# Moving the blends, the weight copies, the casts and the cache copies of a two-layer hybrid decoder step

### What does this kernel compute?

```python
# D_MODEL=1024, D_FF=4096, 2 layers, prompt 4 x 4096 tokens, 128 sample streams x 4 tokens
def trunk(x, ...):
    for l in range(DEPTH):
        h = rms_norm(x, attn_norm[l])
        mix, nk, nv, ns = mixer(h, ...)      # proj = h @ w_in[l] (1024 x 2816), then
                                             # window attention (128) and an HGRN2 recurrence
        x = x + einsum('ble,ed->bld', mix, w_o[l])
        h = rms_norm(x, mlp_norm[l])
        u = square(relu(einsum('bld,df->blf', h, w_up[l])))
        x = x + einsum('blf,fd->bld', u, w_down[l])
    return rms_norm(x, final_norm), ...
# new_cache_k/v = concatenate([cache, new keys/values])[:, -WINDOW:]
```

### What was edited?

- **Blends.** Before, the VectorE blend of tile k+1 stood in the `LX` step, which is planned ahead of `F(k)`, right after the load of tile k+1 is issued. Now it is a step `BLEND` at the start of the tile's own `F`. The GpSimd scaling by `mB` in part 3 likewise leaves `LX` for a step `XS`, placed behind the preceding tile's `F`.
- **Projection weights** of layers 1 and 2: before, GpSimd loaded `w_in` and `w_o` as float32 with a cast to bf16 at the change of layer, waiting for the second-last load each time. Now they are cast ahead into bf16 copies in DRAM (`w_ib`, `w_ob`), and SyncE's queue copies those into SBUF. At the first sample tile the six copies are spread over its loop.
- **Casts.** 32 before, one per MLP pass of groups 1 to 4; 48 now, two per pass of groups 2 to 4.
- **Cache copies** (`CKC`) go from the start of a sample tile to tile 4 of parts 1 and 3.

```diff
+CASTS = ([('in', 1, i) for i in range(6)] + [('o', 1, i) for i in range(2)]
+         + [(w, 1, p) for p in range(NPASS) for w in ('up', 'dn')]
+         + [('in', 2, i) for i in (3, 4, 1, 0, 2, 5)] + [('o', 2, i) for i in range(2)]
+         + [(w, 2, p) for p in range(NPASS) for w in ('up', 'dn')])
...
             add('SJ3', t, j=j)
             yield 1
+            if j % 2 and j > 2 and late_win:
+                l, gi = late_win.pop(0)
+                add('WIN', None, l=l, order=[gi], prior=list(win_proj))
...
-            if t['smp']:
-                add('CKC', t)
+            if t['i'] == 4 and t['part'] in (1, 3):
+                add('CKC', None, sl=t['part'] // 2)
+            scale_x(k)
+            if t['blend'] == 'dve':
+                add('BLEND', t)
+
+        def scale_x(k):
+            if k in loaded and k not in scaled and tiles[k]['part'] == 3 and not tiles[k]['smp']:
+                scaled.add(k)
+                add('XS', tiles[k])
 
         def Fg(k):
             yield from start_F(k)
             if not tiles[k]['smp']:
                 want_x(k + 1)
             yield from F(tiles[k])
+            if k + 1 < n:
+                scale_x(k + 1)
...
-                add('WIN', None, l=tiles[k + 1]['l'], order=list(order), prior=list(win_proj))
+                if tiles[k]['smp']:
+                    late_win.extend((tiles[k + 1]['l'], gi) for gi in order)
+                else:
+                    add('WIN', None, l=tiles[k + 1]['l'], order=list(order), prior=list(win_proj))
...
-                        if 1 <= gi < 5:
+                        for _ in range(2 if 2 <= gi <= 4 else 0):
                             cast = n_use.get('cast', 0)
-                            if cast < 2 * 2 * NPASS:
+                            if cast < len(CASTS):
...
VectorE:
-                    elif t['blend'] == 'dve':
+                elif kd_ == 'BLEND':
...
                     e.scalar_tensor_tensor(out=xt[:], in0=X[3][:], scalar=mA, in1=xt[:], op0=ALU.mult, op1=ALU.add).then_inc(x_bl.h, x_bl.up(t['k']))
...
GpSimd:
-                elif kd_ == 'WIN':
-                    load_w_in(s['l'], s['order'], s['prior'])
-                elif kd_ == 'WO':
-                    p = s['prior']
-                    en.wait_ge(bb_full, (0, p['w1']))
-                    load_w_o(s['l'])
...
-                    elif t['part'] == 3:
+                elif kd_ == 'XS':
...
                         e.tensor_scalar(out=xt[:], in0=xt[:], scalar1=mB, scalar2=None, op0=ALU.mult).then_inc(x_sc.h, x_sc.up(t['k']))
...
SyncE:
+                elif kd_ == 'WIN':
+                    for gi in s['order']:
+                        n = CASTS.index(('in', s['l'], gi))
+                        en.wait_ge(fb_full, s['prior'][gi])
+                        en.wait_ge(w_cast[n % 2], n)
+                        c0, c1 = WGRP[gi]
+                        e.dma_start(out=w_in_sb[:, :, c0:c1], in_=w_ib[s['l'] - 1][gi]).then_inc(win_hw[gi].h, win_hw[gi].up(s['l'], 16))
+                elif kd_ == 'WO':
+                    en.wait_ge(bb_full, (0, s['prior']['w1']))
+                    for hf in range(2):
+                        n = CASTS.index(('o', s['l'], hf))
+                        en.wait_ge(w_cast[n % 2], n)
+                        e.dma_start(out=w_o_sb[:, hf * 4:hf * 4 + 4, :], in_=w_ob[s['l'] - 1][hf]).then_inc(wo_hw[hf].h, wo_hw[hf].up(s['l'], 16))
```

More of the change, by code:

```diff
@@ L152, in plan @@
     loaded = set()
+    scaled = set()
     win_proj = [None] * 6
@@ L155, in plan @@
     h2_last = [None]
+    late_win = []
     def F(t):
@@ L534, in mlp @@
                         load_u(0, up_last.get(state['q'] - 1))
-                        if 1 <= gi < 5:
+                        for _ in range(2 if 2 <= gi <= 4 else 0):
                             cast = n_use.get('cast', 0)
-                            if cast < 2 * 2 * NPASS:
+                            if cast < len(CASTS):
                                 use('cast')
-                                add('CAST', None, n=cast, l=1 + cast // (2 * NPASS), p=cast % (2 * NPASS) // 2, down=cast % 2)
+                                add('CAST', None, n=cast, what=CASTS[cast])
                     nu, nd = len(ups), len(downs)
@@ L673, in build_program @@
     w_db = [[dscr("w_db%d_%d" % (l, p_), [128, 4, D], BF16) for p_ in range(NPASS)] for l in range(3)]
+    w_ib = [[dscr("w_ib%d_%d" % (l, gi), [128, 8, c1 - c0], BF16) for gi, (c0, c1) in enumerate(WGRP)] for l in range(1, 3)]
+    w_ob = [[dscr("w_ob%d_%d" % (l, hf), [128, 4, D], BF16) for hf in range(2)] for l in range(1, 3)]
     hp = dscr("hp", [(NA + 2 * NM + 2) * 128, D], BF16)
@@ L766, in build_program @@
         wu_st, wd_st, w_cast = sigs('wu_st', 3), sigs('wd_st', 2), sigs('w_cast', 2)
+        win_hw, wo_hw = sigs('win_hw', 6), sigs('wo_hw', 2)
         wu_hw, wd_hw = sigs('wu_hw', 3), sigs('wd_hw', 2)
@@ L845, in project @@
                 en.wait_ge(fb_done[fb % 2], fb - 2)
-                en.wait_ge(win_ld[gi], t['l'])
+                en.wait_ge((win_hw if t['l'] else win_ld)[gi], t['l'])
                 for kc in range(8):
@@ L969, in pe_program @@
                             en.wait_ge(bb_done[0], t['oa'])
-                            en.wait_ge(wo_ld[0], t['l'])
+                            en.wait_ge((wo_hw if t['l'] else wo_ld)[0], t['l'])
                         if kc == 4:
                             en.wait_ge(bb_done[1], t['om'])
-                            en.wait_ge(wo_ld[1], t['l'])
+                            en.wait_ge((wo_hw if t['l'] else wo_ld)[1], t['l'])
                         ins = e.matmul(BB[b_][:], lhsT=mixT[:, kc, :], rhs=w_o_sb[:, kc, half * 512:(half + 1) * 512], start=(kc == 0), stop=(kc == 7))
@@ L1514, in dve_program @@
                         e.memset(xt[64:128, :], 0.0).then_inc(x_ms.h, x_ms.up(t['k']))
-                    elif t['blend'] == 'dve':
[L1516 to L1522, removed]
+                elif kd_ == 'BLEND':
+                    xt = xtile(t)
+                    en.wait_ge(x3_ld, t['k'])
+                    en.wait_ge(c_rest, 'all')
+                    if t['part'] == 3:
+                        en.wait_ge(x_sc, t['k'])
+                    else:
+                        en.wait_ge(x_ld[t['xs']], t['k'])
+                    e.scalar_tensor_tensor(out=xt[:], in0=X[3][:], scalar=mA, in1=xt[:], op0=ALU.mult, op1=ALU.add).then_inc(x_bl.h, x_bl.up(t['k']))
                 elif kd_ == 'FIN':
@@ L1641, in pool_program @@
                 elif kd_ == 'CAST':
-                    n, l, p_ = s['n'], s['l'], s['p']
+                    n, (what, l, i) = s['n'], s['what']
                     if n >= 2:
                         en.wait_ge(w_cast[n % 2], n - 2)
-                    if s['down']:
-                        dst, src = w_db[l][p_], w_dn[l][p_ * 512:(p_ + 1) * 512, :].rearrange("(k p) n -> p k n", p=128)
-                        e.dma_start(out=dst, in_=src).then_inc(w_cast[n % 2].h, w_cast[n % 2].up(n, 16))
-                    else:
-                        for h in range(2):
-                            c0 = (2 * p_ + h) * 256
-                            e.dma_start(out=w_ub[l][2 * p_ + h], in_=w_up[l][:, c0:c0 + 256].rearrange("(k p) n -> p k n", p=128)).then_inc(w_cast[n % 2].h, w_cast[n % 2].up(n, 16))
+                    if what == 'in':
+                        c0, c1 = WGRP[i]
+                        parts = [(w_ib[l - 1][i], w_in[l][:, c0:c1])]
+                    elif what == 'o':
+                        parts = [(w_ob[l - 1][i], w_o[l][i * 512:(i + 1) * 512, :])]
+                    elif what == 'dn':
+                        parts = [(w_db[l][i], w_dn[l][i * 512:(i + 1) * 512, :])]
+                    else:
+                        parts = [(w_ub[l][2 * i + h], w_up[l][:, (2 * i + h) * 256:(2 * i + h + 1) * 256]) for h in range(2)]
+                    for dst, src in parts:
+                        e.dma_start(out=dst, in_=src.rearrange("(k p) n -> p k n", p=128)).then_inc(w_cast[n % 2].h, w_cast[n % 2].up(n, 16))
                 elif kd_ == 'P1':
@@ L1866, in sp_program @@
                 elif kd_ == 'CKC':
-                    sl = t['sl']
+                    sl = s['sl']
                     e.dma_start(out=nk_s[sl, :, 0:124, :], in_=ck[sl, :, 4:128, :]).then_inc(o_ck.h, o_ck.up('all', 16))
@@ L1915, in sp_program @@
                         else:
-                            n = ((l - 1) * NPASS + p_) * 2
+                            n = CASTS.index(('up', l, p_))
                             en.wait_ge(w_cast[n % 2], n)
@@ L1931, in sp_program @@
                             else:
-                                n = ((l - 1) * NPASS + p_) * 2 + 1
+                                n = CASTS.index(('dn', l, p_))
                                 en.wait_ge(w_cast[n % 2], n)
```

### What did one profiled run look like?

How to read it: one execution, slowest core, us unless ns; L and a number is a source line. 1 busy time by engine, 2 the same in 40 slices (tenths; PEclk the granted TensorE clock), 3 DMA queues, 4 the chain that set the end, 5 groups by cost and what they waited for, 6 DMA issues and landing times.

```text
span 3376.5 us, 52501 instructions; the slowest of 8 cores (3333.0 to 3376.5 us)
## 1 busy us (share of the span) xinstructions
PE 2650.7 (79%) x15889; PEld 1441.6 (43%) x15889; DVE 1453.2 (43%) x3129; ACT 1323.4 (39%) x3276; POOL 819.7 (24%) x1286
## 2 busy tenths in 40 slices
PE   1667598799999849397888787989886656889698
PEld 0334355355554424144444443545443323444354
DVE  0234245355544426244444443444453223446555
ACT  1433254455445413144444442444344433443312
POOL 2322122222323210032322221222332332321000
PEclk7888799899999969698889898999997778899899
DMA  9269756634464597933334246262232211135622
GB/s 163 47 139 208 184 129 145 165 91 107 107 165 105 112 145 166 209 83 93 79 99 140 99 94 153 82 197 94 82 100 100 69 50 66 41 96 141 197 98 93
DMA packets 255407, 399.67 MB, mean 118 GB/s; under 512 B 72752, under 2 KB 176352, under 8 KB 245856
## 3 DMA queue, kind: packets, MB, share of 16 engines
q1 hardware_dynamic: 157104, 320.02, 29.7%
q0 software_dynamic: 98032, 76.29, 17.3%
HBM read 370.96 MB, written 127.66 MB: 148 GB/s over the span
## 4 chain that ended last, share of the span: by engine, by line
PE 53%; DMA 17%; ACT 10%; issue 8%; DVE 6%; POOL 5%; SPq 2%; ACTq 0%; DVEq 0%; POOLq 0%
PE FB L850 13%; PE MB L1061 13%; PE MB L1069 13%; PE BB L974 5%; DMA w_in_sb<-w_in 4%; DMA X<-x 3%; PE BB L916 2%; DMA wu<-w_up 2%; DMA hTm<-hp 2%; ACT h2r L1079 1%; PE BB L942 1%; PE BB L941 1%; DVE KC L1394 1%; DMA x<-xacc 1%; POOL ft L1689 1%
## 5 line engine op out<-in xcount | busy, mean ns | idle before, releaser
L1061 PE MATMUL MB<-hTm,wu 128*128 128x384 bf16 (+3 forms) x4608 | 741.1, 307 | 171.9 <-DMA hTm<-hp 126.6
L1069 PE MATMUL MB<-wd,uT 128*128 128x512 bf16 x2880 | 764.4, 394 | 49.3 <-DVE uT L1539 33.8
L850 PE MATMUL FB<-w_in_sb,hT 128*128 128x512 bf16 (+1 forms) x2504 | 601.4, 387 | 5.8 <-DVE hT L1356 3.5
L1061 PEld LDWEIGHTS MB<-hTm,wu 128*128 128x128 bf16 x4608 | 427.2, 101 | 411.9 <-issue 215.8
L1545 DVE TENSOR_TENSOR xacc<-MB,xacc 128x512 f32<-128x512 f32 x720 | 490.6, 687 | 199.7 <-PE MB L1069 196.0
L1314 ACT ACTIVATE uT<-MB 128x384 bf16<-128x384 f32 (+3 forms) x576 | 244.1, 426 | 790.0 <-PE MB L1061 788.3
L1539 DVE TENSOR_TENSOR uT<-uT 128x384 bf16<-128x384 bf16 (+3 forms) x576 | 249.7, 435 | 685.9 <-ACT uT L1314 684.1
L1069 PEld LDWEIGHTS MB<-wd,uT 128*128 128x128 bf16 x2880 | 273.0, 101 | 328.0 <-issue 108.9
L850 PEld LDWEIGHTS FB<-w_in_sb,hT 128*128 128x128 bf16 x2504 | 252.8, 103 | 273.1 <-issue 67.3
L1094 ACT ACTIVATE ft<-FB,sstat 128x512 f32<-128x512 f32 x135 | 92.7, 687 | 404.9 <-PE FB L850 404.5
L916 PE MATMUL BB<-tq,KC 128*32 128x32 bf16 (+3 forms) x688 | 84.1, 209 | 182.8 <-DVE KC L1394 182.6
(11 more groups left out here) (204 smaller groups left out, 3432.4 us busy)
## 6 DMA issues: line engine op xcount, KB each, us to landing
wu<-w_ub SPq DMA_DIRECT2D x128, 512.0 KB, 4.0
wd<-w_db SPq DMA_DIRECT2D x64, 1024.0 KB, 5.9
X<-x SPq DMA_DIRECT2D x53, 512.0 KB, 5.3
xp<-X SPq DMA_DIRECT2D x45, 512.0 KB, 4.0
xacc<-xp SPq DMA_DIRECT2D x43, 512.0 KB, 5.3
x<-xacc SPq DMA_DIRECT2D x32, 512.0 KB, 4.2
w_ub<-w_up POOLq DMA_DIRECT2D x32, 512.0 KB, 11.6
w_db<-w_dn POOLq DMA_DIRECT2D x16, 1024.0 KB, 10.4
```

What stands on the lines that cost most here:

```text
L850: ins = e.matmul(FB[fb % 2][:, 0:c1 - c0], lhsT=hT[:, kc, :], rhs=w_in_sb[:, kc, c0:c1], start=(kc == 0), stop=(kc == 7))
L1061: ins = e.matmul(MB[m % 3][:, 0:ntok], lhsT=wu[:, kc, f0:f0 + 128], rhs=hTm[:, kc, s['c0']:s['c0'] + ntok], start=(kc == 0), stop=(kc == 7))
L1069: ins = e.matmul(MB[m % 3][0:np_, :], lhsT=uT[s['ui']][:, fc, s['off']:s['off'] + np_], rhs=wd[:, fc, half * 512:(half + 1) * 512], start= ...
```

### How long did it take before?

| | before |
|---|---|
| time, median of 3 runs | 3379.27 us (3369.78 to 3557.95) |
| the profiled execution | 3377.57 us; span of its slowest core 3376.5 us |
| spans of the 8 cores | 3333.0 to 3376.5 us |
| granted TensorE clock of the cores (1 is full) | 0.892 to 0.900 |
| busy share PE, DVE, ACT, POOL | 79%, 43%, 39%, 24% |

### What happened to the run time?

Change in run time: -4.0%.

| | before | after |
|---|---|---|
| time, median | 3380.5 us (4 runs) | 3245.01 us (4 runs) |
| ratio after to before | | 0.9595, 95% interval 0.9543 to 0.9646 |
| span of the profiled execution's slowest core | 3376.5 us | 3230.6 us |
| PE busy | 2650.7 us (79%) | 2627.9 us (81%) |
| granted clock of the cores | 0.892 to 0.900 | 0.915 to 0.921 |

One of the four runs on each side fell into a slower state of the chip (3557.95 and 3507.42 us, with a lower clock on one half of it); the ratio is that of the other runs.

What follows compares the result with a forecast made beforehand. The prediction took VectorE's blend, waiting for a load only just issued, to set the pace in parts 1 and 3, not TensorE. It summed 3379 - 140 - 40 - 5 + 20 = 3214, rounded to 3215 us, between 3140 and 3290.

Steps and rivals of the forecast that it cites:

- 140 of the 171 us gained: Parts 1 and 3: of VectorE's 171.1 us idle ahead of its 21 blends, 140 were counted as gained by moving them.
- the blend's own 1.28 us stays on the path: At the head of each blend's own tile: the load gets a whole tile to land, the blend's 1.28 us remains.
- 40 of the 77: Projection weights in the chain at the first sample tile and change to K tiles: 77 us together, 40 counted as gained.
- the chain's 46 us at the first sample tile: First sample tile: projection weights stand in the chain of waits for 29.50 + 16.97 us, part of the 77 us.
- The cache copies: 5.: Sample tiles: the cache copies leave them, counted as 5 us gained.
- Casts crowd part 0: 20.: Part 0, PE busy 558 of 620 us: 16 more casts and three groups for all 48 crowd it; 20 us charged.
- the terms add up: Whole kernel: gains and charge were simply summed, 3379 - 140 - 40 - 5 + 20 = 3214 us.
- The way to slower: Groups 2 to 4: paired casts hold up weight stream or GpSimd, 11 us per pass, 264 us lost, 3458 us; slower: 0.03.

### Why was the prediction right, and which terms were off?

The prediction was 3215 us, between 3140 and 3290; measured were 3245.01 us against 3380.5, a ratio of 0.9595 (0.9543 to 0.9646). The direction and the range held. The main cause was named rightly: **the kernel is faster because VectorE no longer stops at the blend for a load that was only just issued.** With the blends (and the scaling ahead of them) alone moved, the kernel took 0.9715 (0.9606 to 0.9824) of the time before; with everything else of the change alone, 1.0023 (0.9982 to 1.0064). PE's idle time ahead of the first matmul behind the blend fell from 182.8 to 54.5 us.

The size owes something to luck: the gains were put 50 us too high (32 for the blends, 13 for the weights, 5 for the cache copies), and the 20 us charged for casts in part 0 did not come, so that the sum is off by 30 us only.

Point by point; the stretches are medians of the 8 cores, in one run of each kernel:

- **"140 of the 171 us gained" from the blends.** With the blends alone moved, the time to the end of the second sample tile fell by 107.8 us. Three parts were sized too high. First, 43.7 us of the 171 belonged to two blends, one at the end of the first sample tile and one right behind it. That tile got 29 us shorter and the next one 23 us longer, a net of 6: the MLP now waits there for the sample tile's row to come back from DRAM, 45.3 us with the blends alone moved and 26.9 before, and the DMA engines are busy for 0.94 of that sample tile (0.88 before). Second, "the blend's own 1.28 us stays on the path" was too little: the blend of tile k+1 had been done a whole tile early, and now ScalarE's statistics and TensorE's transposes follow it directly. The transposes' wait rose from 35.1 to 84.7 us over the run. With the blend planned one step earlier, that wait went, and 18.0 us came back in parts 1 and 3. Third, VectorE had waited 75.8 us for GpSimd's scaling of part 3's inputs, 69.2 of them in the last 10 tiles of that part, and those tiles got 55.6 us shorter. Only in the 9 tiles of part 1 did the whole wait come back: it had been 46.6 us, and they got 47.3 shorter. In the changed kernel that is 46.1, of which about 12.3 us is not the wait itself but TensorE's higher clock.
- **"40 of the 77" from the projection weights.** Beside the moved blends they gave 27 us: 20.2 at the last tile of part 1 and 7.3 in the K tiles. The step that failed was to read the chain's 46 us at the first sample tile as a price: with weights, casts and cache copies moved and the blends left, that tile took 211.8 us and not 203.5. What the halved bytes saved there went elsewhere, to the casts at least in part: in the changed kernel with fewer casts beside that tile it took 150.7 us and not 173.3. At the change of layer the trace puts the gain on GpSimd: its state step had stood behind the loads, and TensorE had waited 19.3 us for it. What the halved bytes alone would have given there, no run shows.
- **"The cache copies: 5."** The second sample tile took 131.2 us in every kernel. The first took 174.3 us with the blends alone moved, the cache copies still in it, and 173.3 in the changed kernel. They gave nothing that can be told from zero.
- **"Casts crowd part 0: 20."** Part 0 didn't grow (1189.8 before, 1183.7 after, where runs differ by more). The three groups that now carry the casts reach beyond it: on the profiled core part 0 has 26 casts and had 21, the first sample tile 8 and had 4, part 1 14 and had 7. The casts weigh on the first sample tile instead: with 4 of them there and not 8, it and the next tile took 34 us less.
- **That the terms add up.** They don't. Blends alone (107.8 us won) and the rest alone (13.5 us lost) make 94.3 us; both together won 141.5. Of the difference, 16 us is in part 1, 7 in part 3 and 7 at the first sample tile and the tile behind it; some 15 us is in part 0, where runs differ by as much. While VectorE still waited for the blends' loads, copies put beside those loads cost 17.4 us in part 1 and 6.8 in part 3; with the loads a tile ahead, the same copies cost nothing there. In part 3 it is the cache copies: the load behind them took 17.28 us and not 6.04. In part 1 a load behind the cache copies took 9.7 us and not 4.7, and beside casts two stores that free a buffer for a load took 8.4 and 10.6 us and not 2.6. The trace shows this; no run left the blends in place and took the casts alone out of part 1.
- **The way to slower**, casts that hold up the weights in each of 24 passes, didn't come: part 0 kept its time though the 1 MB casts took 21.1 us in the median and not 10.4. It showed only where casts met other copies: with the casts spread so that group 5 has two a pass, the last tile of part 1 took 80.3 us and not 45.8, because SyncE needed 44.02 us and not 12.26 to issue the weight copies ahead of an MLP weight load.

### What carries over to other kernels?

A step that needs a fresh load belongs as far behind its issue as the buffers allow, and ahead of its first reader by as much as the next engines take; moved right up against the reader, it gave part of its gain back here. Background copies go into a stretch only once no engine waits there for a load or for the store that frees its buffer: here the same copies cost 17.4 us in part 1 before the blends were moved, and nothing after. So the loads are put ahead first, and the copies are moved second. A transfer that is long in the chain of waits is priced by what starts sooner without it: here 46 us of the chain were worth nothing in one place when those loads alone left it and other transfers ran there, and in the other a 19.3 us wait of TensorE, for another engine's step behind such loads, came back whole (20.7 us).

### What did the runs show of the hardware?

In these runs TensorE's clock was higher where its gaps were shorter. The same matmuls of part 1 took 410.33 us at a mean granted clock of 0.89 and 398.00 us at 0.96, when PE's idle time there fell from 76.2 to 42.8 us. In the last tile of part 1 the clock was 0.85 in 66.5 us with 47.02 us busy, and 1.00 in 45.8 us with 45.25 busy: the upper of its two levels (2.4 GHz) is then granted throughout, and before it fell to the lower one (1.2 GHz) for part of the time. The Trainium skill, in "TensorE: Matmul & The Clock Gate", section "Part 1: The HAM clock gate", says that activity releases the throttle; these rows agree. So an idle gap taken away was worth more than its length: in the 9 tiles of part 1, on the slowest cores, 33.4 us of idle time less made the stretch 45.7 us shorter, the other 12.3 us being the faster matmuls.

A busy DMA system also showed in places that move little themselves. With casts under way, the issue of six weight copies held SyncE for 44.02 us, and for 12.26 without; two stores of 512 KB took 8.4 and 10.6 us to land beside casts, and 2.6 in the kernel before.
